# A second new order of the stages in a prompt section of a hybrid RWKV-7 / mLSTM decoder step

**Profiler page.** The page is one execution under the profiler, slowest core; times in us unless marked ns, Lnnn a source line. Parts: engine busy times, 40 slices in busy tenths (PEclk is TensorE's granted clock), DMA queues, the critical chain, the costliest instruction groups (busy, mean ns, idle before and its releaser), DMA issues.

```text
span 1440.5 us, 44976 instructions; the slowest of 8 cores (1414.0 to 1440.5 us)
## 1 busy us (share of the span) xinstructions
PE 1138.3 (79%) x16184; PEld 930.5 (65%) x16232; DVE 940.1 (65%) x1904; ACT 774.2 (54%) x1583; POOL 195.6 (14%) x323
## 2 busy tenths in 40 slices
PE   7993366655543568899999989999989998989976
PEld 7992245444421456677777767777777777877865
DVE  0011145456633378879879878887988987888764
ACT  1000011321231686878777677678778777866552
POOL 0010014224400001020020002002101002002000
PEclk9995685656667889899999999999999999998979
DMA  8999826564414735256556475575565653764555
GB/s 216 216 219 136 167 66 101 101 109 89 118 37 153 251 104 161 69 178 206 179 198 199 144 240 164 161 216 172 181 198 191 199 191 137 206 198 129 177 158 188
DMA packets 134832, 234.89 MB, mean 163 GB/s; under 512 B 43002, under 2 KB 44347, under 8 KB 134060
## 3 DMA queue, kind: packets, MB, share of 16 engines
q1 hardware_dynamic: 130720, 210.68, 47.7%
q0 software_dynamic: 1152, 18.12, 9.4%
q10 hardware_dynamic: 2748, 3.21, 0.8%
HBM read 236.37 MB, written 31.85 MB: 186 GB/s over the span
## 4 chain that ended last, share of the span: by engine, by line
PE 52%; DVE 19%; issue 10%; DMA 8%; ACT 8%; SPq 2%; DVEq 1%; POOL 0%; ACTq 0%; another core or an unknown queue 0%; POOLq 0%
PE pv L184 34%; PE pa L184 17%; DMA sb_stg<-wblk 3%; DMA sb_wr<-wblk 2%; DVE sb_acc L176 2%; DVE sb_nd L166 2%; SPq L1598 2%; ACT L193 1%; DMA sb_wf<-w_ada 1%; DVE sb_gt L176 1%; ACT sb_junk L193 1%; ACT sb_thz L193 1%; DVE pv L166 1%; DVE sb_oB L166 1%; DMA sb_XY<-n 1%
## 5 line engine op out<-in xcount | busy, mean ns | idle before, releaser
L184 PE MATMUL pv<-sb_hTp,sb_wr 128*128 128x256 bf16 x1760 | 224.0, 284 | 9.1 <-DVE sb_Cm L166 2.0
L184 PEld LDWEIGHTS pv<-sb_hTp,sb_wr 128*128 128x128 bf16 x1760 | 173.1, 102 | 39.6 <-issue 10.9
L184 PE MATMUL pa<-sb_hTp,sb_wr 128*128 128x256 bf16 x1376 | 170.5, 280 | 5.0 <-DMA sb_wr<-wblk 4.3
L184 PEld LDWEIGHTS pa<-sb_hTp,sb_wr 128*128 128x128 bf16 x1376 | 133.3, 100 | 25.8 <-issue 5.4
L193 ACT ACT_TABLE_LOAD x78 | 100.1, 1283 | 34.7 <-PE pa L184 17.9
L176 DVE SCALAR_TENSOR_TENSOR sb_acc<-sb_QKr,sb_pconv,sb_acc 128x256 f32<-128x256 f32 x192 | 84.5, 481 | 11.3 <-DVE sb_bv L166 1.2
L184 PE MATMUL pv<-sb_sT,sb_wf 128*128 128x17 f32 x384 | 82.4, 375 | 2.8 <-DMA sb_wf<-w_ada 2.0
L184 PEld LDWEIGHTS pv<-sb_sT,sb_wf 128*128 128x128 f32 x384 | 82.3, 333 | 3.0 <-issue 3.0
L166 DVE TENSOR_TENSOR sb_TT<-sb_TT,pv 128x256 bf16<-128x256 bf16 x128 | 53.9, 421 | 30.3 <-PE pv L184 12.3
L193 ACT ACTIVATE sb_NN<-pa 128x512 bf16<-128x512 f32 (+1 forms) x119 | 66.2, 563 | 2.5 <-PE pa L184 2.4
L184 PE MATMUL pv<-sb_wr,sb_mg 128*128 128x256 bf16 x512 | 61.3, 281 | 2.9 <-DVE sb_mg L166 2.3
(11 more groups left out here) (565 smaller groups left out, 2814.9 us busy)
## 6 DMA issues: line engine op xcount, KB each, us to landing
sb_wr<-wblk SPq DMA_DIRECT2D x272, 512.0 KB, 4.5
wblk<-wblk_in POOLq DMA_DIRECT2D x34, 512.0 KB, 12.7
sb_stg<-wblk SPq DMA_DIRECT2D x34, 512.0 KB, 7.8
sb_wf<-w_ada SPq DMA_DIRECT2D x24, 512.0 KB, 9.1
sb_xh<-xall SPq DMA_DIRECT2D x16, 512.0 KB, 7.0
sb_xp<-xall SPq DMA_DIRECT2D x16, 512.0 KB, 4.7
y<-sb_xp SPq DMA_DIRECT2D x16, 512.0 KB, 2.9
sb_HsR<-S SPq DMA_DIRECT2D x8, 256.0 KB, 11.6
```

What stands on the lines that cost most here:

```text
L184: return pe.matmul(out, lhsT=lhsT, rhs=rhs, start=start, stop=stop, skip_group_check=True)
```

**Starting point.**

| | us |
|---|---|
| median of 3 runs (lowest to highest) | 1441.63 (1441.16 to 1455.43) |
| profiled execution: its span, slowest of 8 cores | 1440.5 |
| spans of the 8 cores in it | 1414.0 to 1440.5 |
| TensorE matmuls busy | 1138.3 (79%) |
| VectorE busy | 940.1 (65%) |
| ScalarE busy | 774.2 (54%) |
| GpSimd busy | 195.6 (14%) |
| table loads of ScalarE, 78 | 100.1 |

**Task.**

```python
h = rmsnorm(x, g_norm) * (1.0 + ada_scale[:, None]) + ada_shift[:, None]
p = h @ w_in                      # 1024 -> shift cols, z_a, q/k, v, o, i, f, z_b, gl_a, gl_b
ps = p_shift + mu_shift * (prev - p_shift)
r, k, v, wl, al = split_cols(ps, SHIFT_SIZES)
y_a, S_T = rwkv7_mix(r, k, v, wl, al, ...)        # delta-rule state, head layernorm, bonus
out_a = y_a * jax.nn.silu(z_a)
conv = conv_b + sum(buf[:, j:j + T] * conv_w[j] for j in range(4))
q_b, k_b = jnp.split(jax.nn.silu(conv), 2, axis=-1)
hb, C_T, n_T, m_T = mlstm_chunkwise(q_b, k_b, v_b, i_pre, logf, C0, n0, m0)
out_b = jax.nn.sigmoid(o_b) * head_rmsnorm(hb, gn_w) * jax.nn.silu(z_b)
merged = jax.nn.sigmoid(gl_a) * (out_a @ w_up_a) + jax.nn.sigmoid(gl_b) * (out_b @ w_up_b)
x = x + ada_gate[:, None] * (merged @ w_out)
y = rmsnorm(x, g_final)
```

**Modification.** The list SECTION has a new order, and some stages have another offset, so that they stand on the other side of the section's border: of the xLSTM's second pair, the denominator (md) and the z_a gate (za) come in their own section, the decay of the state (mc) in the next one. The norm moves from the head of the list to its end (offset 2), U:-2 becomes U:2 at the end and Y:1 becomes Y:-3 at the start. stage_order starts one section earlier, for the norm. In VectorE's part of za a wait is added: zs of this section may be written once OA of the section before is done.

```diff
@@ -1705,16 +1705,16 @@
 
 CHUNKED = ("A", "L", "T", "W", "U", "H", "Y")
 SECTION = """
-norm:1 za:-1:1 md:-1:1 U:-2 T:-1:5 mf:-1:1 qk:0:1 og:0:0 A:0:0 L:-1:5 ii:0 mn:-1:1 H:-2 A:-1:1 A:-1:3 T:-1:6 L:0:1 mb:-1:1
-head:1:2 head:1:1 zb:0:0 head:1:0 L:0:2 og:0:1 A:-1:4 head:1:3 ct:0:1 A:1:0 mu:-1:1 qk:0:2 cm:0:1 W:-1 m4:-1:1 T:0:2 wl:1 L:1:1
-ix:0 v:0 L:0:3 ct:0:2 ig:0 cm:0:2 U:-1 rkv:1:0:0 A:0:1 L:1:2 qk:0:3 T:0:3 T:1:2 bon:0:1 Y:-2 L:0:4 sg:1:0 L:1:3 A:0:4 ct:0:3 id:0
-A:0:2 T:1:3 T:0:4 H:-1 L:0:5 zb:0:1 L:1:4 Y:-1 A:1:4 T:1:4 W:0 ip:0 T:0:5 sqy:-1:0 A:0:3 cm:0:3 m5:-1:1 rkv:1:0:1 A:1:3 T:1:5
-sqy:-1:1 var:-1:0 rkv:1:0:2 pre1:1:0 if2:0 T:0:6 L:1:5 var:-1:1 post2:-1:0 A:2:0 sq:1:0 gl:-1:0:0 mE:0:0:0 T:1:6 za:0:0 post2:-1:1
-mw:0:0 gl:-1:0:1 mE:0:0:1 qk:1:0 mS:0:0 mk:0:0 kk:1:0 tk:1:0 ep:1:0 ct:1:0 gl:-1:1:0 U:0 gl:-1:1:1 up:-1:0 mn:0:0 A:1:2 pre2:1:0
-mu:0:0 up:-1:1 A:2:2 gl:-1:2:1 mc:0:0 pre3:1:0 md:0:0 L:2:1 mf:0:0 H:0 rkv:1:1:1 rkv:1:1:2 sg:1:1 gl:-1:2:0 pre1:1:1 sq:1:1 T:2:2
-m4:0:0 rkv:1:1:0 L:2:2 bon:1:0 mE:0:1:0 A:3:0 W:1 kk:1:1 mb:0:0 L:2:3 tk:1:1 mk:0:1 up:-1:2 L:3:1 U:1 T:2:3 pre2:1:1 Y:0 gl:-1:3:0
-ep:1:1 gl:-1:3:1 T:2:4 mw:0:1 up:-1:3 A:1:1 L:3:2 L:2:4 T:3:2 A:2:3 A:2:4 mE:0:1:1 H:1 L:3:3 L:2:5 T:2:5 T:3:3 mS:0:1 cm:1:0
-out:-1:0 m5:0:0 A:2:1 out:-1:1 Y:1 A:3:2 W:2 T:2:6 T:3:4 pre3:1:1 fin:-1 mc:0:1 if:1 L:3:4
+og:0:0 mf:-1:1 A:0:0 qk:0:1 L:-1:4 A:-2:1 ii:0 zb:0:0 mn:-1:1 T:-1:5 Y:-3 H:-2 mc:-1:1 A:0:1 A:-1:4 A:-2:3 L:0:1 L:-1:5 head:1:2
+head:1:1 T:-1:6 head:1:0 head:1:3 ix:0 ct:0:1 W:-1 A:1:2 A:-1:3 Y:-2 T:0:2 qk:0:2 L:0:2 U:-1 A:0:2 cm:0:1 mu:-1:1 A:1:0 v:0 L:1:1
+L:0:3 ct:0:2 mb:-1:1 A:0:4 ig:0 L:1:2 T:0:3 wl:1 cm:0:2 qk:0:3 T:0:4 id:0 T:1:2 L:1:3 L:0:4 A:0:3 og:0:1 sg:1:0 ct:0:3 ip:0 if2:0
+T:1:3 mE:0:0:1 m4:-1:1 H:-1 Y:-1 sqy:-1:0 bon:0:1 T:0:5 cm:0:3 pre1:1:0 zb:0:1 T:1:4 L:1:4 L:0:5 W:0 m5:-1:1 rkv:1:0:0 L:1:5
+rkv:1:0:1 T:0:6 sqy:-1:1 var:-1:0 mk:0:0 rkv:1:0:2 T:1:5 A:2:0 A:1:4 var:-1:1 post2:-1:0 za:0:0 U:0 post2:-1:1 gl:-1:0:0 sq:1:0
+mc:0:0 T:1:6 A:3:0 gl:-1:0:1 mE:0:0:0 qk:1:0 mS:0:0 kk:1:0 tk:1:0 L:2:1 mw:0:0 ep:1:0 ct:1:0 gl:-1:1:1 up:-1:0 pre2:1:0 gl:-1:1:0
+up:-1:1 gl:-1:2:0 A:1:3 L:2:2 pre3:1:0 T:2:2 H:0 mn:0:0 rkv:1:1:1 rkv:1:1:2 rkv:1:1:0 mu:0:0 sq:1:1 mk:0:1 sg:1:1 pre1:1:1
+gl:-1:2:1 W:1 L:2:3 T:2:3 L:3:1 md:0:0 kk:1:1 tk:1:1 bon:1:0 A:2:2 L:2:4 U:1 A:1:1 T:2:4 ep:1:1 mw:0:1 up:-1:2 mf:0:0 m4:0:0
+gl:-1:3:0 pre2:1:1 gl:-1:3:1 up:-1:3 L:3:2 Y:0 A:3:2 T:3:2 T:2:5 H:1 m5:0:0 mE:0:1:1 L:3:3 mE:0:1:0 out:-1:0 out:-1:1 A:2:4 L:2:5
+mS:0:1 W:2 T:2:6 T:3:3 fin:-1 pre3:1:1 norm:2 if:1 za:0:1 mb:0:0 md:0:1 T:3:4 U:2 A:3:1 cm:1:0
 """.split()
 
 
@@ -1732,7 +1732,7 @@
 def stage_order():
 
     order = []
-    for s in range(-1, NS + 1):
+    for s in range(-2, NS + 1):
         order += section_stages(s)
     last = order.index(("Y", 4 * NS - 1))
     return order[:last + 1] + [("states",)] + order[last + 1:]
@@ -2751,6 +2751,8 @@
     v, m, V, QV = k.nc.vector, k.m, k.V, k.QV
     pb = v2(QV.take(v))
     v.wait_ge(*m.at("za", "p", s, pr))
+    if s:
+        v.wait_ge(*m.at("OA", "p", s - 1, pr))
     stt(v, k.zs[:, 2 * pr:2 * pr + 2, :], k.thz[:], 1.0, pb, ALU.add, ALU.mult).then_inc(*V.frees(QV))
 
 
```

**Effect.** The edit saved 0.57% of the run time.

| | before | after |
|---|---|---|
| median, 22 runs each (lowest to highest) | 1445.15 us (1438.56 to 1489.17) | 1440.31 us (1429.47 to 1506.69) |
| after : before | | 0.9943, 95% interval 0.9923 to 0.9962 |

The change makes the kernel 0.57% faster, about 8 us: 1441.6 x 0.9943 = 1433.4, beside a forecast of 1434. The medians of all runs lie closer together than the ratio says, because the ratio leaves out runs in which a die was disturbed. The profiled spans are one execution each, and of the slowest core; they hardly differ (1440.5 and 1440.3 us), and the mean over the cores fell by 4.0 us (1431.3 to 1427.3), half of what 22 runs say; the profiled execution before is one of the shorter ones (1440.5 us beside a median of 1445.15). So the traces tell where time went, and the ratio how much.

A forecast was written before the change was run, and what follows sets the result against it. The prediction took TensorE to bound the kernel in the prompt; up to 4.3 us from the denominator's wait and 3 to 4 us from other waits made some 8 us, 1441.6 - 8 = about 1434 us, range 1414 to 1453.

The forecast's parts named there:

- TensorE bounds the kernel in the prompt: In the eight prompt sections TensorE was taken as the bound, busy 92.96 and 94.56 us of 100 in two stretches.
- A section lasts 99.3 us, of which 7 are idle: Each prompt section was put at about 99.3 us: some 92 us of TensorE work and about 7 us idle.
- All that the change can move is the idle time: With no operation added or removed, only TensorE's idle time, 43 to 56 us over eight sections, and the thin ends could move.
- The denominator stage of the second pair gives up to 4.3 us: Moved before the section's border, this stage should free its ring slot sooner, saving up to 4.3 us of TensorE's sb_den waits.
- The last section comes in nearly the same order, so nothing changes there: In the last 80 us TensorE is busy only 59.01 us, but the last section's projections keep nearly the same order.
- The added wait of VectorE costs nothing: VectorE's new wait on the sum of the section before is met long before it is reached, costing nothing.
- If the weight ring runs dry, about 1457 us: Strongest opposite case: four weight buffers run dry by 2 us per section at successive projections, adding 16 us, giving about 1457.
- 8 us in all: Total saving expected over the kernel, some 8 us, from 1441.6 to about 1434 us.
- 3 to 4 for others: Solve steps T:0:3 and T:0:4 move closer and other TensorE waits are reshuffled, credited with 3 to 4 us.

**Why the time was forecast well and the reason was not.**

The main cause of the outcome is TensorE's clock in the middle of the prompt. "Half clock" is time in which the chip granted TensorE 1.2 instead of 2.4 GHz, and a full section is the stretch from one final norm to the next. Over five full sections (mean over the cores) the kernel became 13.0 us shorter, 569.5 to 556.5; in them the time at 1.2 instead of 2.4 GHz fell from 44.8 to 16.2 us. Fitted over the 40 spans of one section (5 sections, 8 cores), a section takes 110.3 + 0.40 us per us at half clock before, and 109.8 + 0.47 after. So the 28.6 us less at half clock are worth 11 to 13 us, and the order itself, by the difference of the two constants, 0.5 us per section. That 0.5 is what is left of two larger amounts: TensorE's idle time rose by 7.8 us over the five sections, and some 10 us of its busy time went that the clock does not explain (about 2 us per section at full clock; why is open). At the ends the clock gave nothing: ahead of the first final norm the half-clock time rose, from 30.2 to 46.4 us, and what that cost there is not told apart. The price is a fit; an experiment bears it out: with the old order untouched and eight filler matmuls per section at the place where the clock fell, the half-clock time fell to 9.0 us and the kernel became 0.56% faster, as much as by the change, while the same fillers in a busy stretch made it 0.82% slower. Part of the distance between these two is idle time that the fillers took up (about 8 us of 17 in the five sections). The Trainium skill, TensorE: Matmul & The Clock Gate, What's actually happening, says that the clock is set by how busy the engine has been recently; by that rule, the trace agrees. The Trainium skill, TensorE: Matmul & The Clock Gate, Terms, puts the loss at half of the throttled time, which would be an estimate of 14 us here, for 11 to 13 by the fit.

- *TensorE bounds the kernel in the prompt.* Right. Filler matmuls in a busy stretch, 13.6 us of columns, cost 12 us.
- *A section lasts 99.3 us, of which 7 are idle.* The idle time was right (34.9 us in five sections); the length was wrong. The norm at the start of a section runs ahead while the pipeline fills, so the span from its first to its last start, divided by seven, mixes short spans with full ones (on one core 43.1 and 83.0 us, then 110.1 to 117.8). From final norm to final norm a section took 113.9 us.
- *All that the change can move is the idle time.* This is the step that failed. In the five full sections idle time rose, from 34.9 to 42.7 us, and the time fell all the same. The profile before showed granted clocks of 0.95 and 0.97 beside the busy times, they were quoted, and nothing was made of them: 9.0 us at half clock in each section are, at 0.40, a term of 3.6 us, half as large as the idle time.
- *The denominator stage of the second pair gives up to 4.3 us.* Its wait (for sb_den) did shrink, from 4.3 to 0.6 us, but waits for the gates' projections (sb_gx 6.7 us, sb_iraw 6.5 us) came in its place. With the second pair's three stages put back alone the kernel stood at 0.9982 of before instead of 0.9943, so they probably carry a part of the gain (the intervals just touch, at 0.996). In the five full sections that was not less idle time (42.7 us with and without them); they were 2.0 us longer and the ends 1.3. In that profile the prompt also started 6.8 us later, ahead of what the edit moves, so that how much the three stages carry, and how, is open.
- *The last section comes in nearly the same order, so nothing changes there.* Half right: with the old order put back for the last sections alone they were only 1.4 us shorter in sum (the last one 3.4 shorter, the one before it, where the orders meet, 2.0 longer), and the total was the same within its interval. But the last two sections took 8.7 us longer after the change. Some 4 us of that is work that stood ahead of the first final norm before; the rest is not told apart.
- *The added wait of VectorE costs nothing.* No cost shows: what it waits for is written by VectorE itself, earlier in its own order, and none of VectorE's idle time before the instructions on sb_zs ended by it. ScalarE waited 5.4 us in all for sb_zs, and nothing did before; that goes with the z_a gate's new place, for all that the waits tell. TensorE waited 0.2 us for it. The wait was not tried alone.
- *If the weight ring runs dry, about 1457 us.* It did not: TensorE's wait for a weight block was 0.3 us, for 4.0 before.
- *8 us in all.* The sum met the measured 8.2 us by luck: 4.3 for one wait and 3 to 4 for others, both idle time, stood for a gain by the clock, while the idle time grew. In the profiled executions the gain is 13 us in the middle less 9 at the ends (4 of them shifted work), which is 4 and not 8.

Not tried: the fillers in the new order, where 16.2 us at half clock are left in the middle and 46.4 us ahead of the first final norm; and the norm of the next section moved alone, which would tell how much of the idle time at the section's start the block of sums of squares on ScalarE makes.

**What to carry to other kernels.**

Where TensorE is the bound, read the granted clock in pieces of a few microseconds at the same place of several sections, and price it (here 0.40 to 0.47 us per us at half clock) before the waits; here short gaps among narrow matmuls cost more than their own length. A few filler matmuls in a slot that is held anyway are a cheap test of that, and here as good as a new order of the whole list. Measure a section between marks at its end, in full sections, and count what work lies ahead of the first mark and behind the last.

**What the hardware showed that was not expected.**

The clock fell although TensorE never stood idle for long: in the two pieces of 3 us ahead of a fall before the change it was busy for 1.86 and 1.70 us, in the second almost only in narrow matmuls, and no gap was longer than 1.0 us. Ahead of 28 such falls, on the six cores with complete records, the longest gap was 0.5 to 1.1 us.

VectorE's multiply-add of the convolution has two inputs in SBUF. Before the change all 192 of the profiled core took about 482 ns; after it, some take up to 1.47 us. Before:

```profile
L176 DVE SCALAR_TENSOR_TENSOR sb_acc<-sb_QKr,sb_pconv,sb_acc x192: 475/482/488, 496.5 to 1316.1; 128x256 f32<-128x256 f32 x192
```

After:

```profile
L176 DVE SCALAR_TENSOR_TENSOR sb_acc<-sb_QKr,sb_pconv,sb_acc x192: 471/483/1468, 501.7 to 1316.1; 128x256 f32<-128x256 f32 x192
```

The slow ones stand where GpSimd splits the gates into bf16 parts (the stage ip), which now comes right behind ct:0:3. VectorE and then GpSimd, from 752 us on:

```profile
752.48 3.84 DVE L176 SCALAR_TENSOR_TENSOR sb_acc<-sb_QKr,sb_pconv,sb_acc 128x256 f32<-128x256 f32 x4
```

```profile
752.85 1.15 POOL L166 TENSOR_TENSOR sb_gx<-sb_gx,sb_g 8x512 f32<-8x512 f32 x1
754.13 0.62 POOL L180 CAST sb_gmid<-sb_gx 8x512 bf16<-8x512 f32 x1
754.89 1.15 POOL L166 TENSOR_TENSOR sb_g<-sb_gx,sb_gmid 8x512 bf16<-8x512 f32 x1
```

Four in a row took 3.84 us instead of 1.93, and on the three cores looked at, those that overlapped GpSimd's steps on sb_gmid took 0.99 us in the mean, those that overlapped nothing 0.48. On the profiled core's page the sum for this operation rose from 84.5 to 101.7 us. The Trainium skill, SBUF — State Buffer, Who interferes with whom, says that a VectorE instruction with two SBUF inputs contends with a GpSimd instruction that reads SBUF; by that rule, the trace agrees. What these 17 us cost the total was not tried; VectorE was busy for 88% of the five full sections after the change, and TensorE's new waits for sb_iraw are waits for it.
